# Sums of squares: seven tiles added on GpSimd, two products with ones on TensorE, and all low halves of weights on VectorE

## What was changed

The diff, without a few lines of the waits' bookkeeping. In the first norm of the first layer nothing changes: there VectorE adds the squares up already. For the other six sums (two rmsnorms inside the layers and the one between them, the last one, and the two layernorms) GpSimd adds the squares of tiles 0 to 6 into a part of the tile "normed", and TensorE multiplies ones with that sum and with the squares of tile 7. The 28 low halves that GpSimd made in the first layer go to VectorE, which makes all 174.

```diff
+    sq_part = nt[:, :, :].rearrange("p a n -> p (a n)")[:, SPAN * (KT + 1) + GATHERED + SHIFT:][:, 0:MAIN[0]]
...
-    def pool_lowers(p):
-        l, kind, _ = PANEL_LIST[p]
-        return l == 0 and p > AHEAD and p % 3 == 2 and (kind in ("gc", "wc", "wo", "ug", "uu") or kind in ("d0", f"d{THIRDS[1][0]}"))
-
     def lowered(p):
-        return ("w_lo_pool" if pool_lowers(p) else "w_lo"), p
+        return "w_lo", p
...
     (GpSimd)
-            if step == "panel" and p[0] + AHEAD < PANELS and pool_lowers(p[0] + AHEAD):
-                q = p[0] + AHEAD
-                w = width(q)
-                pool.wait_ge(*upto("w_hi", q))
-                GP.tensor_tensor(wl[:, q % WS, 0:w], raw[:, q % RAWS, 0:w], f(wh[:, q % WS, 0:w]), ALU.subtract).then_inc(*up(*lowered(q)))
+            if step in ("sqsum", "ln") and (l, a, b) != (0, 1, KT - 1) and 1 <= (b or 0) < KT - 1 and (step == "sqsum" or a == "sqsum"):
+                key, n = (l, "ln" if step == "ln" else a), CF_OUT[l] if step == "ln" else norm_n(l, a)
+                if b == 1:
+                    pool.wait_ge(*upto("sq", (*key, 0)))
+                else:
+                    pool.wait_ge(*upto("sq_pooled", (*key, b - 1)))
+                pool.wait_ge(*upto("sq", (*key, b)))
+                before = sq[:, 0, 0:n] if b == 1 else sq_part[:, 0:n]
+                GP.tensor_tensor(sq_part[:, 0:n], before, sq[:, b % 2, 0:n], ALU.add).then_inc(*up("sq_pooled", (*key, b)))
...
     (TensorE; the same for the layernorm)
-                if b == 0 and a == 2:
+                if b < KT - 1:
+                    continue
+                if a == 2:
                     pe.wait_ge(*upto("ln_var", l))
-                elif b == 0 and l:
+                else:
                     pe.wait_ge(*upto("rms", (l - 1, 2)))
+                pe.wait_ge(*upto("sq_pooled", (l, a, b - 1)))
+                T.matmul(PS[:, B_OUT, 0:n], ones, sq_part[:, 0:n], start=True, stop=False)
                 pe.wait_ge(*upto("sq", (l, a, b)))
-                T.matmul(PS[:, B_OUT, 0:n], ones, sq[:, b % 2, 0:n], start=b == 0, stop=b == KT - 1).then_inc(*up("sq_sum", (l, a, b)))
+                T.matmul(PS[:, B_OUT, 0:n], ones, sq[:, b % 2, 0:n], start=False, stop=True).then_inc(*up("sq_sum", (l, a, b)))
...
     (ScalarE, before it squares tile b; the same for the layernorm)
                 elif b >= 2:
-                    act.wait_ge(*upto("sq_sum", (l, a, b - 2)))
+                    act.wait_ge(*upto("sq_pooled", (l, a, max(b - 2, 1))))
...
     (VectorE)
         def following(p):
-            if p + AHEAD < PANELS and not pool_lowers(p + AHEAD):
+            if p + AHEAD < PANELS:
                 weights_lo(p + AHEAD)
```

More of the change, by code:

```diff
@@ L713, in _ @@
                 n = CF_OUT[l]
-                if b == 0:
-                    pe.wait_ge(*upto("ln_mean", l))
+                if b < KT - 1:
+                    continue
+                pe.wait_ge(*upto("ln_mean", l))
+                pe.wait_ge(*upto("sq_pooled", (l, "ln", b - 1)))
+                T.matmul(PS[:, B_OUT, 0:n], ones, sq_part[:, 0:n], start=True, stop=False)
                 pe.wait_ge(*upto("sq", (l, "ln", b)))
-                T.matmul(PS[:, B_OUT, 0:n], ones, sq[:, b % 2, 0:n], start=b == 0, stop=b == KT - 1).then_inc(*up("sq_sum", (l, "ln", b)))
+                T.matmul(PS[:, B_OUT, 0:n], ones, sq[:, b % 2, 0:n], start=False, stop=True).then_inc(*up("sq_sum", (l, "ln", b)))
             elif step == "values":
@@ L890, in _ @@
                 elif b >= 2:
-                    act.wait_ge(*upto("sq_sum", (l, a, b - 2)))
+                    act.wait_ge(*upto("sq_pooled", (l, a, max(b - 2, 1))))
                 elif a == 2:
-                    act.wait_ge(*upto("sq_sum", (l, "ln", KT - 2 + b)))
+                    act.wait_ge(*upto("sq_sum", (l, "ln", KT - 1)))
                 elif l:
-                    act.wait_ge(*upto("sq_sum", (l - 1, 2, KT - 2 + b)))
+                    act.wait_ge(*upto("sq_sum", (l - 1, 2, KT - 1)))
                 A.activation(sq[:, b % 2, 0:n], norm_src(l, a, b), ACT.Square).then_inc(*up("sq", (l, a, b)))
@@ L1001, in _ @@
                     act.wait_ge(*upto("scores", (l, len(UNITS[l]) - 1)))
-                act.wait_ge(*upto("sq_sum", (l, 1, KT - 1) if b < 2 else (l, "ln", b - 2)))
+                act.wait_ge(*(upto("sq_sum", (l, 1, KT - 1)) if b < 2 else upto("sq_pooled", (l, "ln", max(b - 2, 1)))))
                 A.activation(sq[:, b % 2, 0:n], acc(l)[:, b, :], ACT.Square).then_inc(*up("sq", (l, "ln", b)))
```

## What the kernel has to compute

```python
def rmsnorm(x, g):
    y = x * lax.rsqrt(jnp.mean(x * x, axis=-1, keepdims=True) + NORM_EPS)
    return y * g

def layernorm(x, g, b):
    xc = x - jnp.mean(x, axis=-1, keepdims=True)
    y = xc * lax.rsqrt(jnp.mean(xc * xc, axis=-1, keepdims=True) + NORM_EPS)
    return y * g + b

def trunk_layer(x, ...):
    proj = rmsnorm(x, p['norm1_g']) @ p['w_in']
    ...
    y_cf = jax.nn.silu(layernorm(cf_conv, p['cf_ln_g'], p['cf_ln_b'])) @ p['w_cf_out']
    ...
    x = x + (g_attn * y_attn + g_sc * y_sc + g_cf * y_cf) @ p['w_o']
    h = rmsnorm(x, p['norm2_g']) @ p['w_up']
    h, new_ffn = causal_dwconv(h, ffn_hist, p['ffn_conv_w'])
    hg, hu = jnp.split(h, 2, axis=-1)
    x = x + (jax.nn.silu(hg) * hu) @ p['w_down']
```

## Baseline

| | |
|---|---|
| time, median of 3 | 1012.22 us (1009.8 to 1069.89) |
| profiled execution | 1007.84 us; span of its slowest core 1006.1 us |
| busy share of the span | PE 94%, PEld 89%, DVE 64%, ACT 41%, POOL 44% |
| chain that ended last, by engine | PE 67%, DVE 23%, ACT 5%, issue 3%, DMA 1% |
| low halves on DVE (L1027) | x146, mean 1257 ns |
| low halves on POOL (L613) | x28, mean 2372 ns, 353.8 to 599.7 us |
| products with ones for the squares (L700, L717) | x64 and x32 instructions, two to a product |

### One profiled run, no edit

The page is one execution under the profiler, slowest core; times in us unless marked ns, Lnnn a source line. Parts: engine busy times, 40 slices in busy tenths (PEclk is TensorE's granted clock), DMA queues, the critical chain, the costliest instruction groups (busy, mean ns, idle before and its releaser), DMA issues.

```text
span 1006.1 us, 19694 instructions; the slowest of 8 cores (1002.8 to 1006.1 us)
## 1 busy us (share of the span) xinstructions
PE 944.0 (94%) x7420; PEld 899.5 (89%) x7420; DVE 639.7 (64%) x1439; ACT 416.8 (41%) x935; POOL 443.6 (44%) x639
## 2 busy tenths in 40 slices
PE   6998888999998989999999999899999999999994
PEld 5998776766998989989999999899979999999994
DVE  6899965655998676558768588847744321243341
ACT  5442356674542674456556465100441061221130
POOL 1799999999996022113222220288884000000001
PEclk8999989999999999999999999999999999999998
DMA  9744543322455555526665655798768999899970
GB/s 246 212 142 136 145 123 105 97 93 85 126 169 144 160 170 187 164 88 182 178 188 168 207 169 181 235 270 252 233 187 183 299 315 280 254 269 307 292 222 13
DMA packets 53421, 188.06 MB, mean 187 GB/s; under 512 B 6980, under 2 KB 7311, under 8 KB 53253
## 3 DMA queue, kind: packets, MB, share of 16 engines
q1 hardware_dynamic: 51408, 183.38, 61.7%
q0 software_dynamic: 1760, 2.75, 1.2%
q10 hardware_dynamic: 160, 0.69, 0.3%
HBM read 185.86 MB, written 1.06 MB: 186 GB/s over the span
## 4 chain that ended last, share of the span: by engine, by line
PE 67%; DVE 23%; ACT 5%; issue 3%; DMA 1%; POOL 0%; SPq 0%; DVEq 0%; ACTq 0%; POOLq 0%
PE ps L674 29%; PE ps L681 11%; PE ps L682 11%; PE ps L683 11%; DVE w_lo L1027 7%; DVE acc_short L1035 4%; PE ps L774 3%; PE ps L750 1%; DMA w_slots<-in_weights 1%; ACT w_hi L785 1%; PE ps L761 1%; PE ps L700 1%; DVE normed L1291 1%; DVE xn_hi_lo L1300 1%; DVE tmp L1190 1%
## 5 line engine op out<-in xcount | busy, mean ns | idle before, releaser
L681 PE MATMUL ps<-xn_hi_lo,w_hi 128*128 128x258 f32 (+3 forms) x944 | 278.6, 295 | 7.6 <-DVE q_kv L1137 2.6
L682 PE MATMUL ps<-xn_hi_lo,w_hi 128*128 128x258 f32 (+3 forms) x944 | 274.1, 290 | 0.0
L683 PE MATMUL ps<-xn_hi_lo,w_lo 128*128 128x258 f32 (+3 forms) x944 | 274.0, 290 | 0.0
L785 ACT ACTIVATE w_hi<-w_slots 128x1024 fp32r<-128x1024 f32 (+1 forms) x174 | 181.9, 1048 | 132.4 <-PE ps L683 105.4
L674 PE MATMUL ps<-xn_whole,w_slots 128*128 128x128 f32 (+2 forms) x1888 | 224.7, 279 | 5.5 <-DVE xn_whole L1256 2.7
L674 PEld LDWEIGHTS ps<-xn_whole,w_slots 128*128 128x128 f32 x1888 | 219.7, 193 | 9.5 <-issue 7.8
L1027 DVE TENSOR_TENSOR w_lo<-w_slots,w_hi 128x1024 fp32r<-128x1024 f32 (+1 forms) x146 | 183.3, 1257 | 23.8 <-ACT w_hi L785 23.2
L681 PEld LDWEIGHTS ps<-xn_hi_lo,w_hi 128*128 128x128 f32 x944 | 181.8, 193 | 15.8 <-issue 9.1
L608 POOL TENSOR_TENSOR acc_short<-acc_short,tap_products 128x258 f32<-128x258 f32 (+1 forms) x270 | 170.7, 632 | 40.7 <-POOL tap_products L605 1.2
L682 PEld LDWEIGHTS ps<-xn_hi_lo,w_hi 128*128 128x128 f32 x944 | 182.1, 193 | 0.3
L683 PEld LDWEIGHTS ps<-xn_hi_lo,w_lo 128*128 128x128 f32 x944 | 181.6, 192 | 0.3
(11 more groups left out here) (169 smaller groups left out, 1251.1 us busy)
## 6 DMA issues: line engine op xcount, KB each, us to landing
w_slots<-in_weights SPq DMA_DIRECT2D x316, 512.0 KB, 5.0
w_slots<-in_weights SPq DMA_DIRECT2D x32, 448.0 KB, 4.7
x_layer<-in_xt SPq DMA_DIRECT2D x4, 448.0 KB, 6.7
vec<-in_vecs SPq DMA_DIRECT2D x1, 800.0 KB, 15.1
q_kv<-in_types ACTq DMA_DIRECT2D x1, 516.0 KB, 6.8
cos_sin<-in_trig POOLq DMA_DIRECT2D x1, 448.0 KB, 6.8
cos_sin<-in_trig POOLq DMA_DIRECT2D x1, 392.0 KB, 8.9
out_y<-x_layer POOLq DMA_DIRECT2D x8, 39.0 KB, 2.6
```

Source lines behind the costliest of these rows:

```text
L681: T.matmul(out, wh[:, p % WS, ch], hi[:, x], start=k == 0, stop=False)
L682: T.matmul(out, wh[:, p % WS, ch], lo[:, x], start=False, stop=False)
L683: end = T.matmul(out, wl[:, p % WS, ch], hi[:, x], start=False, stop=last)
L785: A.activation(wh[:, p % WS, 0:w], raw[:, p % RAWS, 0:w], ACT.Copy).then_inc(*up("w_hi", p))
```

## On the chip

Faster: a run takes 0.68% less time than it did.

The changed kernel takes 1003.95 us (median of 8 runs, 1001.06 to 1082.49) where the kernel before takes 1009.7 (8 runs, 1007.56 to 1069.89). The ratio is 0.9932, with a 95% interval of 0.9918 to 0.9945: 6.9 us less, between 5.6 and 8.3.

What follows compares the result with a forecast made beforehand. The prediction took TensorE to set the pace where the change acts. About 11.5 us of removed products, less 2 us lost to VectorE's added subtractions, made some 9 us less (0.9%): 1003 us, range 993 to 1016.

Steps and rivals of the forecast that it cites:

- All eighteen pairs of the first layer count 0.43 us, 7.7 us in all: First layer's three sums on TensorE: each of eighteen removed pairs of products with ones saves 0.43 us, 7.7 us together.
- several microseconds a tile for its additions: GpSimd, adding squares for the sums: it was taken to have several microseconds a tile for this.
- At most 4.1 us from the eighteen pairs of the second layer: Second layer's three sums on TensorE: eighteen removed pairs of two steps, 0.114 us a step, save at most 4.1 us.
- about 11.5: Both layers' sums on TensorE: the removed products with ones save about 11.5 us in all.
- The low halves cost 2 us net over the up panels: Up panels: 28 more VectorE subtractions, 34 us, mostly come back as stalls vanish; 2 us lost over 22 pairs.
- The stalls in which VectorE's product took 2.38 us: Up panels: VectorE's product took 2.38 us beside a GpSimd subtraction, a like-sized subtraction 0.43; moving low halves removes this stall.
- VectorE becomes the pace, 1035 us: Rival: all 34 us of VectorE subtractions fall on the path, only 11.5 us come back; slower by over 2%, chance 0.05.

## Afterwards

### Why the prediction was right in its total and wrong in two of its terms

The forecast was 9 us less, 0.9%; measured were 6.9 us (5.6 to 8.3), inside the range. Two terms were off by some 5 us, one each way, and nearly cancelled: that the total came out close is luck. The forecast of 1003 us, beside 1003.95 measured, is closer still for one more reason: it started from 1012.2 us, the median of the first three runs, and the median of eight is 1009.7.

**The main cause.** The time falls because six of eight pairs of products no longer stand between TensorE's panels in the four sums where TensorE is the pace, and because one GpSimd instruction no longer holds VectorE up at the last turn before the mixed output (the product of the merged branches with the output weights). The first part is 3.35 us in the second layer (three sums, 1.11 to 1.13 each) and some 2.2 us in the first (the sum over the mixed output: 20.81 us from square to square with the low halves moved alone, 18.64 with the sums moved as well). The second part is 2.9 us (1.4 to 4.3): moving that single subtraction of weights from GpSimd to VectorE, and nothing else, gave 0.9971 of the time before.

**All eighteen pairs of the first layer count 0.43 us, 7.7 us in all: wrong.** The step that failed was to read TensorE's pace from the up panels and take it for all three sums of that layer. Six pairs count, with 2.2 us. The other twelve, in the first layernorm and in the norm between the layers, bring nothing that the time shows: with these two sums alone on GpSimd the kernel took 1.0012 of the time before (0.9999 to 1.0024), though TensorE had some 5.2 us less to do. In the layernorm the chain of centring, squaring and adding ends later than TensorE's panel, so TensorE waits for GpSimd (1.1 us in the changed kernel). At the norm between the layers VectorE gathers without a gap and is the pace; TensorE's wait of 2.7 us for VectorE's operand became a wait of 3.9 us for GpSimd's last sum, with 0.2 us left for the operand, and behind it TensorE's granted clock fell on all eight cores, where it had fallen on five. The forecast let GpSimd have several microseconds a tile for its additions: that held for the panels of the mixed output, not for these two places.

**At most 4.1 us from the eighteen pairs of the second layer: right.** It is 3.35 us, 0.19 us a pair. (With the 7.7 us of the first layer that is 11.8; the forecast wrote about 11.5.)

**The low halves cost 2 us net over the up panels: wrong, and of the other sign.** The step that failed was to count 2 us lost because VectorE, with all subtractions, would be level with TensorE there, 5.9 us against 5.8 for a pair of up panels. The 5.9 us were the distance from pair to pair, with VectorE's waits in it. In the changed kernel VectorE is busy for 5.21 of 5.93 us, TensorE for all of them, so 0.7 us of a pair are free, and the stretch from the first to the last up panel is 164.71 us before and 164.70 after. The stalls in which VectorE's product took 2.38 us were real and are gone, and were worth nothing there, for TensorE did not wait for them. The one stall that was worth something stood elsewhere: at 407 us, just before the mixed output, where the last low half of the merged tile is wanted at once. TensorE waited 1.8 us for it in the kernel before, and five of eight cores were then granted 0.57 to 0.65 of the clock from 409.5 to 413.5 us. The prediction had seen that GpSimd's subtraction holds up VectorE and did not ask where TensorE stands behind VectorE.

**VectorE becomes the pace, 1035 us:** this rival did not come. VectorE had 28 more subtractions, some 34 us, and its busy time rose by 11.2 us (639.7 to 650.9), the stage of the up panels by nothing.

The Trainium skill, page "SBUF — State Buffer", section "Who interferes with whom", says that a VectorE instruction with two SBUF inputs contends with a GpSimd instruction that reads SBUF, and that the order of issue decides which of two contending instructions is blocked. This trace agrees: the two subtractions that began 0.26 us after GpSimd's took 2.71 us where they take 0.77 without it, and the last of them ended 0.61 us after GpSimd's did.

**What stays open.** The first layernorm's stage varies by some 3 us from core to core with the granted clock, so a few tenths of gain there can't be told from none: where the clock stays full in it, it takes 50.7 to 51.8 us on seven cores of the kernel before and 50.0 to 51.2 on three of the changed one. The clock falls in it on one core before and on five after, but it did so on six with the one low half moved, where nothing there is changed. Of the gains of the stages, 8.67 us on the mean of the cores, the span of the mean core shows 8.3 (1004.5 to 996.2) and that of the slowest core, which sets the time, 6.8 (1006.1 to 999.3). The slowest two cores of the changed kernel are 3 us behind the mean already ahead of the layernorm. The two parts do not simply add up either: with all the sums moved and the 28 low halves left on GpSimd the kernel took 1002.56 and 1003.71 us, where the kernel before took 1007.76 and 1011.66 in the same rounds, so most of the gain is there without the second part. These are two runs each; how much of the 2.9 us is left beside the moved sums was not measured apart.

### What to carry to other kernels

Busy share says which engine is the pace on the mean of the span; before work is taken off it, look for each place separately at what its next instruction waits for. Work taken off an engine that is about to wait mostly lengthens the wait. When two engines hold each other up, most of the stalls may be free: find the one behind which the pacing engine waits, and move that instruction first. Here 1 of 28 brought the same 2.2 us before the mixed output and 0.7 us in it as all 28.

### What the hardware showed that was not expected

- The holding up goes both ways. GpSimd's addition of 258 columns took 1.41 us in the mixed panels of the changed kernel, each beside a subtraction of weights that VectorE had begun 0.4 us earlier, and 0.76 us at 636.11 in the norm between the layers, where it began 0.2 us ahead of VectorE's next instruction with two inputs.
- A wait of TensorE of 1.8 us cost more than itself: behind it the granted clock fell to half on five of the eight cores of the kernel before for part of the next panels, and the mixed output, from the first to the eighth square, lasted 21.8 to 22.1 us on these five and 20.8 on the other three.
- The clock's drops differ from core to core in one and the same execution: near 361 us one of the eight cores shows one in the kernel before and six in the kernel with one low half moved, where nothing is changed at that place.
- TensorE's granted clock was 0.81 from 660 to 800 us on cores 2 to 5, two of each die, with the low halves alone moved, and 1.00 on the other four cores; on core 2 TensorE was busy all of these 140 us and started 931 instructions, on core 0 1123.
